# Which chunks of modulation are loaded first, where DeltaNet's beta is applied, and where the expert row index is made

**Profiler page.** How to read it: one execution, slowest core, us unless ns; L and a number is a source line. 1 busy time by engine, 2 the same in 40 slices (tenths; PEclk the granted TensorE clock), 3 DMA queues, 4 the chain that set the end, 5 groups by cost and what they waited for, 6 DMA issues and landing times.

```text
span 2297.0 us, 23638 instructions
## 1 busy us (share of the span) xinstructions
PE 2063.2 (90%) x8828; PEld 1097.3 (48%) x8828; DVE 814.4 (35%) x1652; ACT 445.9 (19%) x839; POOL 238.2 (10%) x249
## 2 busy tenths in 40 slices
PE   3999999998999958999799999998899995899995
PEld 1548775544444443333254777554444453333331
DVE  0434565526011341221553466452501143212225
ACT  0132114123100131111123211412300121101111
POOL 3013341000000000000001334100000000000000
PEclk8999999999999969999999999999999997999998
DMA  9422204145333239999812220413123325999994
GB/s 313 142 99 89 74 15 148 50 155 166 110 110 110 76 126 408 419 421 422 350 57 96 78 74 15 147 51 119 30 98 110 110 92 207 414 417 421 420 421 167
DMA packets 109343, 421.71 MB, mean 184 GB/s; under 512 B 6626, under 2 KB 6946, under 8 KB 78416
## 3 DMA queue, kind: packets, MB, share of 16 engines
q1 hardware_dynamic: 100976, 393.66, 44.8%
q0 software_dynamic: 8288, 26.97, 3.5%
HBM read 413.26 MB, written 7.34 MB: 183 GB/s over the span
## 4 chain that ended last, share of the span: by engine, by line
PE 72%; DMA 13%; DVE 8%; ACT 4%; issue 2%; SPq 1%; POOL 0%; DVEq 0%; POOLq 0%; ACTq 0%
PE bank L408 22%; DMA ring<-in_exp_w_up 10%; PE bank L560 9%; PE bank L929 7%; PE bank L512 5%; PE bank L841 5%; PE bank L950 5%; PE bank L576 4%; PE bank L964 2%; DMA ring<-in_w_mod 2%; PE bank L446 2%; DVE shared L2006 1%; PE bank L738 1%; PE bank L748 1%; PE bank L794 1%
## 5 line engine op out<-in xcount | busy, mean ns | idle before, releaser
L408 PE MATMUL bank<-ring,xt 128*128 128x512 f32 x1248 | 542.0, 595 | 5.8 <-ACT shared L1492 2.7
L408 PEld LDWEIGHTS bank<-ring,xt 128*128 128x128 f32 x1248 | 236.4, 190 | 305.1 <-issue 302.7
L929 PE MATMUL bank<-ring,shared 128*64 128x512 f32 x1280 | 299.5, 607 | 43.9 <-DMA ring<-in_exp_w_up 27.2
L929 PEld LDWEIGHTS bank<-ring,shared 128*64 128x64 f32 x1280 | 109.4, 139 | 215.0 <-issue 121.7
L560 PE MATMUL bank<-shared 128*128 128x128 f32 x1408 | 171.4, 279 | 1.6 <-ACT shared L1389 1.5
L560 PEld LDWEIGHTS bank<-shared 128*128 128x128 f32 x1408 | 164.9, 191 | 13.0 <-issue 5.9
L2006 DVE TENSOR_TENSOR shared<-shared,bank 128x512 f32<-128x512 f32 x20 | 21.2, 1062 | 383.3 <-PE bank L929 383.3
L950 PE MATMUL bank<-ring,shared 128*64 128x512 f32 x640 | 141.9, 595 | 1.5 <-ACT shared L1522 1.5
L512 PE MATMUL bank<-xt,ring 128*128 128x384 f32 x384 | 124.3, 486 | 2.1 <-DVE xt L1587 2.1
L841 PE MATMUL bank<-ring,qkvp 128*128 128x512 f32 x288 | 124.7, 592 | 0.0
L1196 POOL TENSOR_TENSOR shared<-shared,cst 128x512 f32<-128x512 f32 x84 | 107.6, 1298 | 135.4 <-DVE shared L1693 72.9
(11 more groups left out here) (350 smaller groups left out, 2156.5 us busy)
## 6 DMA issues: line engine op xcount, KB each, us to landing
ring<-in_exp_w_gate SPq DMA_DIRECT2D x80, 1024.0 KB, 7.5
ring<-in_exp_w_up SPq DMA_DIRECT2D x80, 1024.0 KB, 9.8
ring<-in_exp_w_down SPq DMA_DIRECT2D x80, 1024.0 KB, 10.2
ring<-in_w_in SPq DMA_DIRECT2D x32, 2048.0 KB, 9.9
ring<-in_w_mod SPq DMA_DIRECT2D x24, 2048.0 KB, 8.1
ring<-in_w_branch SPq DMA_DIRECT2D x6, 2048.0 KB, 7.6
ring<-in_w_out SPq DMA_DIRECT2D x4, 2048.0 KB, 7.9
token_rows<-shared POOLq DMA_DIRECT2D x6, 512.0 KB, 2.9
```

Of the source, the lines that this page charges most:

```text
L408: mm = pe.matmul(ps[:, 0:width], xtv[:, k, t * P:(t + 1) * P], w_of(k), start=(k == 0), stop=(k == KC - 1))
L929: mm = pe.matmul(ps[u * SLOTS:(u + 1) * SLOTS, :], xg[:, at:at + SLOTS], w[:, u, k, :], start=(part == k == 0), stop=(part == 1 and k == 3))
```

**Timings so far.**

| | us |
|---|---|
| median of 3 runs | 2302.38 (2296.13 to 2306.19) |
| the profiled execution | 2298.83 |
| its span, first to last instruction | 2297.0 |
| TensorE busy | 2063.2 (90%) |
| DVE busy | 814.4 (35%) |
| ACT busy | 445.9 (19%) |
| POOL busy | 238.2 (10%) |

**Task.**

```
k_beta = k * beta[..., None]
lower = where(strict, einsum('bhnid,bhnjd->bhnij', k_beta, k) * decay, 0)
rhs = concat([v * beta[..., None], k_beta * exp(gc)[..., None]])
u, w = split(triangular_solve(lower + eye(C), rhs))
a_intra = where(incl, einsum('bhnid,bhnjd->bhnij', q, k) * decay, 0)
v_new = u - w @ S
o = (q * exp(gc)) @ S + a_intra @ v_new
S = S * exp(gc[-1]) + (k * exp(gc[-1] - gc)).T @ v_new
```

**Change tried.**

- In layer 0 only modulation chunks 0 to 3 come before the projection; chunks 4 to 11 take eight places in the DeltaNet, the linear attention and the attention projections (`MOD_LATE`; layer 1 has its six as before). DVE adds the bias in two steps. The other constants are issued ahead of the seventh chunk of the ring, and POOL's small parameters, but for the taps, when the fourth has arrived. The pads are cleared first.
- The gate columns of the mixers are spread, and copied by ACT, right before the transposes of the mix. `gate` is free until then and holds the scores.
- k.q and k.k are made once for each tile; ACT copies them to `gate` and both directions read them there. The beta row is gone: the four heads of the matrix are multiplied by beta as a scalar for each partition, and beta is applied to the solution instead of to the right side.
- The row index of the first pair, its table for the way back and the one-hot table of the second pair are made ahead of the job list.

```diff
+MOD_LATE = (range(4, 12), range(6, 12))
...
+        def scores(t, name):
+            at = (max(t - 1, 0) * 2 + ("qk", "kk").index(name)) * W5
+            return gate[:, at:at + W5]
...
-                    for j in range(6):
+                    for j in range(4):
                         mod_rows(0, j)
                         mod_columns(0, j)
-                if l == 0:
-                    pe.wait_ge(sem("consts_in"), 16)
-                pe.wait_ge(sem(f"params{l}_in"), 16 * 7)
+                pe.wait_ge(sem("taps_in"), 16 * DEPTH)
...
+                pe.wait_ge(sem("consts_in"), 16)
+                pe.wait_ge(sem(f"params{l}_in"), 16 * 6)
                 narrow_rows(mod_bank, l * 2 + 1, lambda k: smv[:, l, k, 0:16]).then_inc(sem("narrow_rows"), 1)
...
-                gate_rows(l, 0)
-                mod_rows(l, 6)
+                mod_rows_at(l, 0)
...
                         pe.matmul(ps[:, :], c("ones"), gd(d, "y"), start=True, stop=True).then_inc(ready, 1)
-                        ps, ready = take(pe, ("brow", n))
-                        pe.matmul(ps[:, :], c("ones"), gd(d, "m"), start=True, stop=True).then_inc(ready, 1)
-                        ps, ready = take(pe, ("qk", n))
+                    for t in ((0,), (1, 2), ())[p]:
+                        k_t = lambda h: qk[:, 4 + h, COL[t]:COL[t] + P]
+                        q_t = lambda h: qk[:, h, COL[t]:COL[t] + P]
+                        ps, ready = take(pe, ("qk", l, t))
                         heads(ps, k_t, q_t, ready)
-                        ps, ready = take(pe, ("kk", n))
+                        ps, ready = take(pe, ("kk", l, t))
                         heads(ps, k_t, k_t, ready)
-                    mod_columns(l, 6 + p)
-                    mod_rows(l, 7 + p)
+                    mod_columns_at(l, 1 + p)
+                    mod_rows_at(l, 1 + p)
                     fill(8)
...
-                for name in ("dk", "dv"):
+                for i, name in ((6, "dk"), (7, "dv")):
+                    mod_columns_at(l, i)
+                    mod_rows_at(l, i)
...
+                gate_rows(l, 0)
                 for k in range(KC):
                     ps, ready = take(pe, ("mixt", l, k))
...
+                    if l == 0 and n == 2 * RING:
+                        sp.dma_start(cst[:, P + 32:], consts[:, P + 32:]).then_inc(sem("consts_in"), 16)
                     if l == 0 and n == RING:
-                        sp.dma_start(cst[:, P + 32:], consts[:, P + 32:]).then_inc(sem("consts_in"), 16)
                         sp.dma_start(xv[:, 0, :], a["x_prompt"][0]).then_inc(sem("x_in"), 16)
...
+            pads()
+            pool.wait_ge(slot_in[0], 32)
             for l in range(DEPTH):
                 pin = sem(f"params{l}_in")
...
-                                           wide(col(GG + t * 8 + d * 4, 4), P), ALU.mult)
-                        pool.tensor_tensor(gd(d, "m").rearrange("p (h i) -> p h i", h=H), fan(c("ident"), H),
-                                           wide(col(BETA + t * 8 + d * 4, 4), P), ALU.mult).then_inc(sem("gdn_rows"), 1)
+                                           wide(col(GG + t * 8 + d * 4, 4), P), ALU.mult).then_inc(sem("gdn_rows"), 1)
...
+                        for t in (((0,), ()), ((1,), (2,)), ((), ()))[p][d]:
+                            for name in ("qk", "kk"):
+                                ps, free = full(act, (name, l, t))
...
+                                act.activation(scores(t, name), ps[:, :], ACT.Copy).then_inc(free, 1)
...
+                gates_out(l, 0)
                 for k in range(KC):
                     ps, free = full(act, ("mixt", l, k))
...
-                        psb, freeb = full(dve, ("brow", n))
-                        psq, freeq = full(dve, ("qk", n))
-                        dve.tensor_tensor(gd(d, "a"), psq[:, :], gd(d, "dt"), ALU.mult).then_inc(freeq, 1)
-                        psk, freek = full(dve, ("kk", n))
-                        dve.tensor_tensor(gd(d, "lt"), psk[:, :], gd(d, "dt"), ALU.mult).then_inc(freek, 1)
-                        drained(dve, ("kk", n))
-                        dve.tensor_tensor(gd(d, "lt"), psb[:, :], gd(d, "lt"), ALU.mult).then_inc(freeb, 1)
+                        drained(dve, ("kk", l, t))
+                        for h in range(H):
+                            ins = dve.scalar_tensor_tensor(out=gd(d, "lt", h), in0=scores(t, "kk")[:, h * P:(h + 1) * P],
+                                                           scalar=col(BETA + at + h, 1), in1=gd(d, "dt", h), op0=ALU.mult, op1=ALU.mult)
+                        ins.then_inc(sem("lower_set"), 1)
+                        drained(dve, ("qk", l, t))
+                        dve.tensor_tensor(gd(d, "a"), scores(t, "qk"), gd(d, "dt"), ALU.mult).then_inc(sem("intra_set"), 1)
...
-                        ins = dve.tensor_tensor(h4(gd(d, "y")), h4(vtok[:, t, :]), wide(col(BETA + at, 4), P), ALU.mult)
...
-                        link(dve.tensor_copy(gd(d, "x"), ps[:, :]))
-                        dve.tensor_tensor(h4(gd(d, "m")), h4(ps[:, :]), wide(col(ETAIL + at, 4), P), ALU.mult).then_inc(free, 1)
+                        link(dve.tensor_tensor(h4(gd(d, "x")), h4(ps[:, :]), wide(col(BETA + at, 4), P), ALU.mult))
+                        dve.tensor_tensor(h4(gd(d, "m")), h4(ps[:, :]), wide(col(BETAIL + at, 4), P), ALU.mult).then_inc(free, 1)
...
                 pick(before, (0, 1), (0, 0))
+                slots_in(before + l)
+                slots_kept(before, first=True)
+                back_set(before)
+                pick(before + 1, (2, 3), (0, 0))
...
                 turns = turns_of(dve, l)
-                slots_in(before + l)
-                slots_kept(before, first=True)
-                back_set(before)
-                pick(before + 1, (2, 3), (0, 0))
                 slots_in(before + (l + 1))
```

More of the change, by code:

```diff
@@ L221, in col @@
             return small[:, at:at + n]
-        BETA, GG, GC, TOTC, EGC, ETOT, ETAIL, BEGC = (24 * n for n in range(8))
+        BETA, GG, GC, TOTC, EGC, ETOT, ETAIL, BETAIL = (24 * n for n in range(8))
         AB, EXPA, LAM, LPROD, SS, RS, NM, SUMP, RP, ST, MV, RTR, GSEL, NMR = 192, 216, 224, 228, 360, 376, 392, 396, 400, 228, 428, 440, 1062, 1068
@@ L457, in mod_columns, with mod_rows_at, mod_columns_at @@
                     mm = pe.matmul(mod_bank[:, at:at + 2], mrow[:, b * P:(b + 1) * P], c("fold", 0, 2), start=True, stop=True)
+                if l == 0 and j == 3:
+                    mm.then_inc(sem("mod_first_done"), 1)
                 if j % 6 == 5:
                     mm.then_inc(sem("mod_done"), 1)
+            def mod_rows_at(l, i):
+                if i < len(MOD_LATE[l]):
+                    mod_rows(l, MOD_LATE[l][i])
+            def mod_columns_at(l, i):
+                if i <= len(MOD_LATE[l]):
+                    mod_columns(l, MOD_LATE[l][i - 1])
             def narrow_rows(ps, cleared, w_of):
@@ L763, in _ @@
                     chunk_end[name, l, 0] = (name, l, T - 1)
+                mod_columns_at(l, 8)
                 if l + 1 < DEPTH:
@@ L1104, in _, with pads @@
             for l in range(DEPTH):
+                pool.dma_start(convrow[:, l * P:(l + 1) * P], a["gdn_conv"][l].rearrange("k (c p) -> (k c) p", p=P)).then_inc(sem("taps_in"), 16)
+            def pads():
+                for at in (0, 130, 388):
+                    ins = pool.memset(qk[:, :, at:at + 2], 0.0)
+                ins.then_inc(sem("pads"), 1)
+            pads()
+            pool.wait_ge(slot_in[0], 32)
+            for l in range(DEPTH):
                 pin = sem(f"params{l}_in")
@@ L1311, in modulate @@
                 shift, scale = (0, 8) if which == 0 else (24, 32)
-                act.wait_ge(sem("mod_out"), l * 2 + which + 1)
+                if l == which == 0:
+                    act.wait_ge(sem("mod_first"), 1)
+                else:
+                    act.wait_ge(sem("mod_out"), l * 2 + which + 1)
                 for k in range(1, KC, 2):
@@ L1322, in mod_rows_in, with mod_rows_in_at @@
                 act.activation(mrow[:, :], ps[:, :], ACT.Copy).then_inc(free, 1)
+            def mod_rows_in_at(l, i):
+                if i < len(MOD_LATE[l]):
+                    mod_rows_in(l, MOD_LATE[l][i])
             for l in range(DEPTH):
                 if l == 0:
-                    for j in range(6):
+                    for j in range(4):
                         mod_rows_in(0, j)
@@ L1433, in _ @@
                     act.activation(gl_dec, ps[:, :], ACT.Copy).then_inc(free, 1)
-                mod_rows_in(l, 11)
+                mod_rows_in_at(l, 5)
                 branch_root(act, l, 1)
                 branch_ot(act, l, 1)
-                for name, v in (("dq", dqv), ("dk", dkv), ("dv", dvv)):
+                for i, name, v in ((None, "dq", dqv), (6, "dk", dkv), (7, "dv", dvv)):
+                    if i:
+                        mod_rows_in_at(l, i)
                     for t in range(T):
@@ L1581, in modulate @@
```

(15 more changed lines are left out.)

61 lines of the change are left out of this document (30 added, 31 removed).

**Estimate beforehand.** Bytes bound the start, TensorE the DeltaNet, DMA the expert loop. -25.5 + 5.4 - 3.8 - 16.6 - 11 = -51.5 took 2298.83 to 2247 us, put at 2250 since the profiled execution lay 3.5 below the median; range 2236 to 2268.

**Outcome.** Faster: a run takes 2.4% less time than it did.

The changed kernel takes 2245.52 us (median of four runs, 2243.08 to 2253.07) against 2300.99 for the one before: a ratio of 0.9764, 95% interval 0.9732 to 0.9797. Its profiled execution is the slowest of the four, 2253.07 us with a span of 2251.1. Four more runs in a later series gave 2240.44 to 2254.65 (median 2247.91, beside 2299.23 for the kernel before); the median of all eight is 2245.5. Forecast were 2250 us, 2236 to 2268.

The account below looks back on a forecast made before the run.

Parts of the forecast that it names:

- Start: Layer 0 before the projection: fourth chunk lands at 34.4 us, projection starts at 45.1 instead of 70.61, -25.5 us (-18.9 to -29.9).
- rival (e): Start: gain given back because POOL's parameters land as late as the projection is earlier; 2275 to 2300 us, chance 0.04.
- Two chunks: Two modulation chunks moved to layer 0's last two attention projections: +5.4 us of TensorE (+5 to +7.3), loads hidden.
- Gate columns: Moved from ahead of the DeltaNet pairs to the mix: -4 a layer there, +2.1 before the mix, -3.8 for both layers.
- Scores: DeltaNet pairs: shared scores and no beta row save TensorE 21.2 us, waits for the inverse cost 4.6; -16.6 (-21 to -8).
- The rule of the Trainium skill: DeltaNet inverse: DVE instructions with two SBUF inputs block against POOL's SBUF reads; 8.2 us lost instead of 4.6.
- Rival (a): DeltaNet: the inverse chain, 14 to 15 us, becomes the bound of every pair; 2258 to 2261 us, chance 0.14.
- rival (d): DeltaNet level loops: new waits drop TensorE's clock to 1.2 GHz; six loops add 117 us, giving 2367; chance 0.04.
- Row index: Experts: index written ahead of the job list, so gather and expert loop start 5.5 us earlier a layer; -11 (-5 to -11).
- Rival (c): Experts: the index is early but the token rows aren't, so the gather gains nothing; 2261 us, chance 0.06.
- The sum: Whole kernel: all terms together give -51.5 us, from 2298.83 to 2247, put at 2250.

Follow-up runs that it names:

- b_start: Kernel before with only the new start (four chunks first, constants and small parameters later, two chunks into layer 0) and gate columns at the mix: 2270.43 us, ratio 0.9865.
- a_params: Changed kernel without POOL's wait for the fourth modulation chunk, so its small parameters are issued from the start again: 2258.84 us, ratio 0.9839.
- b_scores: Kernel before with only shared scores, no beta row, beta on the partition, and gate columns at the mix: 2274.11 us, ratio 0.9877.
- b_gates: Kernel before with only the gate columns moved to the mix: 2299.68 us, ratio 1.0005.
- b_index: Kernel before with only the row index moved ahead of the job list: 2288.84 us, ratio 0.9952.
- a_late: Changed kernel with DVE's product of the decays and k.q moved behind both starts of the inverse: 2241.13 us, ratio 0.9751.

**Why the prediction was right, and where its steps were off.**

*Start* (forecast -25.5; measured -27.4, and -30.1 in `b_start`). The mechanism was right: the landing moved. The mis-sized step is "at the average to 59.89 us (17.4 MB) that is ... 34.4 us": that average holds POOL's packets, which the change itself moves out of the stretch, so the rate without them was the one to take. The fourth chunk's product starts at 30.44, and at 30.4 to 30.8 in every trace with the new start and neither packets nor constants early; that is the lower end that the prediction had (30, from 372 GB/s). `a_params` shows it from the other side. Behind the chunk 12.7 us passed instead of 10.7 in the profiled execution, with x's transposes at 5.24 us and a granted clock of 0.52, but 9.7 in the second profile and 10.0 in `b_start`. The projection's start moves between executions of the old order, too: 67.89 to 70.61 in the kernel before, `b_scores`, `b_gates` and `b_index`, against 40.23 to 43.66 in the two profiles of the changed kernel, `a_late` and `b_start`. The means are 27.4 us apart, the ends 24.2 and 30.4, so the gain itself isn't clear of the forecast; the chunk's landing is. The parameters and the constants were late for no one: rival (e) had no ground, with 42 us of cover.

*Two chunks* (+5.4): 5.5 us of TensorE, in `b_start` and in the whole, with hidden loads, as said. The +6.4 of the table also holds products whose clock differs between the executions: over the 110 us behind the pairs it was granted at 1.00 in the kernel before and in `b_start`, at 0.98 in the changed one.

*Gate columns* (-3.8 for both layers). -3.7 a layer ahead of the pairs and +1.8 ahead of the mix, as forecast (-4, +2.1), read from `b_gates`; but by time the move alone is worth nothing that can be measured, with 4 us to either side. The prediction's point that the next work inherits the slow clock is seen twice, 3.38 and 3.64 us for a chunk of 1.92, and in `b_gates` on the transposes. The 3.64 that it took for the slow chunk was no sign of that clock, though: it is from the start, where the granted clock reads 1.00 from 5 to 35 us. In `b_gates` the 3.64 stand at 0.50.

*Scores* (-16.6): -19.2 (-9.6 and -9.7). The removals were right: the first pair is 3.5 us shorter, the second 1.7, the third 4.3, of 3.5, 1.7 and 5.3 that TensorE loses. The chain's length was nearly right, too: the last inverse start ends 13.9 us after the first pair's start and 13.1 after the third's, where 14.2 and 12.7 had been taken. The mis-sized term is what that costs, "the first pair loses 0 to 1.5, the third 0 to 2.6; I take 1.0 and 1.3": it lets TensorE wait for the second direction from the moment at which it asks for the first, but the first direction's four transposes, 0.60 us, come between, and the wait of 0.25 for ACT behind them falls away. So the first pair waits 0.19 us and loses nothing, and the third waits 1.18 and loses 0.9. The rule of the Trainium skill that spoke against this part does act, but not as priced (8.2 us lost; 21.2 less the 19.2 gained are 2.0). The prediction put the blocking on DVE's score product; DVE came first, POOL waited (1.65 and 2.25 us for cuts of 1.27), and only the second direction of the third pair had no cover left. Rival (a) fell: the second pair doesn't wait, and rival (d) too: clock 1.00 in the level loops.

*Row index* (-11): -5.6 and -5.8 from the position product to the gathered rows, -10.3 us by time alone. Rival (c) fell.

*The sum.* Up to the second layer's gathered rows -56.9 us against -51.5, the start short by 1.9 and the scores by 2.6. The second expert loop then took 11.0 us more than before's in the profiled execution; no term held that, and it isn't shown to belong to the change. So it is luck that the profiled 2253 lies near the 2250: the terms were short, and a longer loop more than made up for them. The median of the eight runs, 2245.5, lies 4.5 us under the forecast, on the side on which the terms were short.

Some slips of the prediction changed nothing here. If 11 of the 21 us stay, (a) comes by its own figures to 2256 (2250 + 16.6 - 11), not to 2258 to 2261. In (d) three slow loops, 58 us, would already outweigh the 51. And the slow end of the two chunks, 7.3, is 2 x 3.64 without their columns.

**What to carry to other kernels.**

Where the DMA engines are full, read GB/s and not only the share: moving a megabyte of small packets out of the stretch brought the awaited chunk 11.9 us forward at the same share, nearly four times its bytes. When estimating what a stretch takes after something leaves it, use the rate without that thing. Before moving TensorE's work into a gap of a few microseconds at a start, look at the granted clock of what comes next, since one slow stretch can give back the gain. And before explaining a difference of a few microseconds between two traces, take a second trace of the same kernel: here its start moved by 3 us and its last loop by 4.6.

**What the runs showed of the hardware that was not expected.**

- POOL's queue needed 20% of the 16 DMA engines' 30 us for a megabyte, SP's 8.9% alone and 10.0% when the two ran together.
- Where a DVE and a POOL instruction that both read SBUF overlapped, the later one paid in most rows: POOL's cut took 1.65 instead of 1.27 us behind one product of DVE, 2.25 behind two in a row, DVE's subtraction 1.75 instead of 0.68 behind POOL's cut. The second of those two in a row (270.34) took its usual 0.68, although POOL's cut had begun 0.44 us earlier.
- The same expert loop ran at 396 to 418 GB/s over its first 180 us in different executions, with a granted clock of 0.96 to 1.00; two executions of the changed kernel had 396 and 407.
